# A padded row pitch for the weight stream of a hybrid decoder block on eight cores

### What does this kernel compute?

```python
mod = jax.nn.silu(c) @ w_ada[layer] + b_ada[layer]
sh_m, sc_m, gt_m, sh_f, sc_f, gt_f = jnp.split(mod[:, None, :], N_MOD, axis=-1)
h = rmsnorm(x, norm_mix_g[layer]) * (1 + sc_m) + sh_m
proj = h @ w_in[layer]                      # qa, ka, va, qi, ki, wi, qr, kr, vr, gr
att = dsa_attention(qa, ka, va, qi, ki, wi)
ret = retention_group(qr, kr, vr, gr)
x = x + gt_m * (jnp.concatenate([att, ret], axis=-1) @ w_out[layer])
h = rmsnorm(x, norm_ffn_g[layer]) * (1 + sc_f) + sh_f
# peer_ffn: scores from h @ w_pq, 16 experts of 16384 for each token and head,
# then sum of gate * gelu(u_emb[e] . h) * v_emb[e]
x = x + gt_f * peer_ffn(h, w_pq[layer], sub_keys[layer], u_emb[layer], v_emb[layer])
return rmsnorm(x, norm_final_g)
```

### What was edited?

Each row of `stream` gets 64 floats (256 bytes) of zeros behind it, so that in memory a row begins 8448 bytes after the one before it. The transfers read the first 2048 floats of each row only. Their number, their order, the bytes that they move and where these land in SBUF stay. The gathers and every other input stay.

```diff
 UNIT = 2048
+PITCH = UNIT + 64
...
-                sp.dma_start(unit(n)[:], stream[n]).then_inc(slot_loaded[n % RING], 16)
+                sp.dma_start(unit(n)[:], stream[n, :, 0:UNIT]).then_inc(slot_loaded[n % RING], 16)
...
+    def pitched(w):
+
+        return np.pad(w, [(0, 0)] * (w.ndim - 1) + [(0, PITCH - UNIT)])
+
...
-        "stream": np.concatenate([source[part] for part in STREAM]),
+        "stream": pitched(np.concatenate([source[part] for part in STREAM])),
```

### What did one profiled run look like?

One profiled execution on the slowest core, in us unless ns is written; L12 is line 12 of the kernel. 1 busy time (PEld: TensorE's weight loads), 2 busy tenths in 40 slices (PEclk: granted clock), 3 DMA queues, 4 the chain that ended last, 5 costly groups with the idle time before them and its releaser, 6 DMA issues.

```text
span 284.4 us, 3558 instructions; the slowest of 8 cores (282.5 to 284.4 us)
## 1 busy us (share of the span) xinstructions
PE 172.2 (61%) x1423; PEld 78.8 (28%) x1423; DVE 137.4 (48%) x356; ACT 38.1 (13%) x94; POOL 42.4 (15%) x46
## 2 busy tenths in 40 slices
PE   0694696996699999995558452347533433433433
PEld 0561165443343446553143121111000000000000
DVE  0333023069971889904030858707454445445552
ACT  2340030000103100123002013101000000000020
POOL 3000000000000000000000274115763233500000
PEclk9999568999799999998559955555555555555555
DMA  6999999999999999999999999999999999999950
GB/s 154 310 343 328 344 333 336 347 345 345 331 348 330 316 350 331 350 333 335 348 324 347 350 343 325 343 324 335 351 334 346 341 332 334 349 332 338 303 199 20
DMA packets 13551, 91.21 MB, mean 321 GB/s; under 512 B 1664, under 2 KB 1936, under 8 KB 3040
## 3 DMA queue, kind: packets, MB, share of 16 engines
q1 hardware_dynamic: 7920, 54.87, 56.7%
q0 software_dynamic: 5328, 33.90, 35.2%
q10 hardware_dynamic: 288, 2.23, 2.8%
HBM read 90.86 MB, written 0.13 MB: 320 GB/s over the span
## 4 chain that ended last, share of the span: by engine, by line
DMA 61%; PE 22%; DVE 6%; issue 4%; SPq 4%; POOL 3%; POOLq 0%; ACT 0%; DVEq 0%
DMA ring<-stream 37%; PE ps L800 14%; DMA ring<-experts,eid 12%; DMA ring<-experts,half_id 11%; SPq L300 4%; DVE ring L520 3%; PE ps L765 1%; PE ps L1026 1%; POOL ring L323 1%; POOL ring L332 1%; PE ps L790 1%; PE ps L808 1%; PE ps L969 1%; PE ps L853 1%; PE ps L770 1%
## 5 line engine op out<-in xcount | busy, mean ns | idle before, releaser
L1026 PE MATMUL ps<-ring,lhs 128*32 128x256 f32 x256 | 34.6, 631 | 51.2 <-DVE lhs L717 46.0
L323 POOL DMA_INDIRECT ring<-experts,eid x28 | 31.9, 1138 | 193.5 <-DVE eid L673 157.6
L800 PE MATMUL ps<-ring,h 128*128 128x512 f32 x128 | 58.8, 617 | 0.0
L726 DVE CUSTOM_DVE_ANT_0 shared<-ring,shared 128x1024 f32<-128x1024 f32 x32 | 39.3, 1229 | 37.1 <-DMA ring<-experts,eid 34.6
L800 PEld LDWEIGHTS ps<-ring,h 128*128 128x128 f32 x128 | 24.8, 198 | 30.2 <-issue 30.1
L765 PE MATMUL ps<-ring,c_col 128*32 128x256 f32 x192 | 19.3, 550 | 20.8 <-DMA ring<-stream 20.8
L1026 PEld LDWEIGHTS ps<-ring,lhs 128*32 128x32 f32 x256 | 7.3, 140 | 78.5 <-issue 69.8
L520 DVE CUSTOM_DVE_ANT_0 ring<-ring,c_row 128x1024 f32<-128x1024 f32 x24 | 27.8, 1219 | 0.1
L437 ACT ACTIVATE gelus<-dots 128x1 f32<-128x1 f32 x32 | 6.4, 202 | 74.4 <-DVE dots L726 74.4
L339 ACT ACTIVATE shared<-ps 128x512 f32<-128x512 f32 (+1 forms) x16 | 7.8, 516 | 62.9 <-PE ps L808 24.9
L765 PEld LDWEIGHTS ps<-ring,c_col 128*32 128x32 f32 x192 | 6.8, 142 | 32.3 <-DMA ring<-stream 25.5
(11 more groups left out here) (203 smaller groups left out, 165.5 us busy)
## 6 DMA issues: line engine op xcount, KB each, us to landing
ring<-stream SPq DMA_DIRECT2D x52, 1024.0 KB, 32.1
h<-xT ACTq DMA_DIRECT2D x1, 1152.0 KB, 8.7
h<-keys_in ACTq DMA_DIRECT2D x1, 1024.0 KB, 12.0
ring<-experts,eid POOLq DMA_INDIRECT x28, 34.1
kiwi<-kiwi_in POOLq DMA_DIRECT2D x1, 288.0 KB, 11.4
tab<-tables SPq DMA_DIRECT2D x1, 192.0 KB, 27.3
ring<-experts,half_id POOLq DMA_INDIRECT x8, 32.8
out<-wide_junk SPq DMA_DIRECT2D x1, 128.0 KB, 1.7
```

Of the source, the lines that this page charges most:

```text
L323: pool.indirect_dma_start(out=unit(n)[:], out_offset=None, in_=experts, in_offset=bass.IndirectOffsetOnAxis(ap=eid[:, j:j + 1], axis=0)).t ...
L726: e.tensor_tensor_reduce(u_prod, unit(n)[:, 0:D], h_spread, 1.0, 0.0, ALU.mult, ALU.add, dots[:, j:j + 1]).then_inc(dot_ready, 1)
L800: last = e.matmul(ps[:, banks[c], :], h[:, k, P * c:P * c + P], block_w, start=(k == 0), stop=(k == KC - 1))
L1026: last = e.matmul(ps[quarter(dq), EXPERTS, 0:DQ], lhs[j % LHS_RING][:], unit(n)[:, first:first + DQ], start=(j == 0), stop=(j == N_GATHERS ...
```

### How fast was the old version?

| | before |
|---|---|
| median of 3 runs | 287.45 us (286.73 to 287.67) |
| time of the profiled execution | 286.62 us |
| its span (core 2, the slowest) | 284.4 us |
| spans of the 8 cores | 282.5 to 284.4 us |
| TensorE busy (matmul) | 172.2 us (61%) |
| VectorE busy | 137.4 us (48%) |
| bytes moved by DMA, mean rate | 91.21 MB, 321 GB/s |
| HBM read | 90.86 MB |
| largest reading of the 40 slices | 354 GB/s |
| `ring<-stream` on the chain that ended last | 37% |

### What was predicted before the run?

The prediction took the kernel to be bound by its loads: 54.5 MB of stream at 338 GB/s are 161 us before and after, so the time stays at about 287.3 us. It gave 287.2 us, range 281.5 to 290.5 us.

### Did it help?

About level: a run takes 0.3% less time than it did.

| | before | after |
|---|---|---|
| median of 20 runs | 287.5 us (286.45 to 288.54) | 286.62 us (285.88 to 287.22) |
| ratio | | 0.997, 95% interval 0.9956 to 0.9984 |
| time of the profiled execution | 286.62 us | 286.81 us |
| spans of the 8 cores | 282.5 to 284.4 us | 282.3 to 284.6 us |

The change makes the kernel 0.3% faster, 0.9 us of 287.5. The interval excludes no change, and its middle lies on the border between "within 0.3%" and "faster by over 0.3%". The two profiled executions do not show the gain: the one of after is 0.2 us longer. So the traces are read here for what stayed, and the 0.9 us has to be looked for in the timed runs. Some executions have one die slower than the other and are left out of every comparison; in this document that concerns only the kernel with rows 524288 bytes apart, of whose five runs three are left out.

What follows compares the result with a forecast made beforehand.

Steps and rivals of the forecast that it cites:

- within 0.3%: Case of the whole kernel's time staying within 0.3% of before; chance 0.47.
- faster by over 0.3%: Case of the whole kernel getting more than 0.3% faster; chance 0.32.
- no change in speed as the likeliest case: Whole kernel: time within 0.3% of before, at about 287.3 us; chance 0.47.
- That the loads bind the kernel: From 10 us on: DMA engines busy 0.99 to 1.00 of each stretch, stream at 337 to 339 GB/s.
- That the change moves no byte and no packet: Stream loads: no byte or packet removed or added; only the start of each row moves.
- That the rate is a common ceiling: Stream and gather loads: both held to one rate, 21.3 and 21.2 GB/s an engine.
- That the ceiling doesn't ask where a row begins: Stream loads: new row starts leave the rate at 338 GB/s, 161 us before and after.
- The size of the term: Stream loads: 54.5 MB at 338 GB/s take 161 us before and after the change.
- The fast rival: Stream: new pitch spreads crowded rows, 354 GB/s, 154 us, kernel near 280 us; faster by over 0.3% had chance 0.32.
- The slow rival: Stream: gaps cost as if read, 3.1% or 5.0 us more, 292.5 us; slower by over 0.3% had chance 0.21.

### Why was the prediction right, and in which step it wasn't?

The prediction was 287.2 us, with no change in speed as the likeliest case; the measured time is 286.62 us, 0.3% below the 287.5 us of before (interval of the ratio 0.9956 to 0.9984).

**That the loads bind the kernel: right.** On the slowest core the 16 DMA engines are busy for 0.98 to 1.00 of every stretch from 10 to 250 us, before and after, at 334 to 342 GB/s.

**That the change moves no byte and no packet: right.** Both traces have 7920 packets and 54.87 MB on the stream's queue.

**That the rate is a common ceiling: right, and it is the main cause of the outcome.** The ceiling lies in something that cores share, by the signs a pair of neighbours. The same kernel on one core alone moved 420 GB/s in place of 338 and took 241.2 us in place of 290.3 on the same chip. With all eight cores at work the mean packet of the stream took 383.5 ns before and 383.2 ns after the change: new addresses did not raise what the cores have to share, and so the time hardly moved. On four cores, 0 to 3 by the names in the trace, the rate was still 337 to 343 GB/s, so it is no ceiling of the whole chip. With rows 524288 bytes apart the rates of cores 0 and 1 went up and down together, and so did those of 2 and 3, 4 and 5, 6 and 7 (correlation 0.97 to 0.99), and those of no other two.

**That the ceiling doesn't ask where a row begins: wrong.** This is the step that failed. It was argued from the gathered rows, which lie scattered and move at 340 GB/s, as fast as the rows that touch. Three other distances between rows show what that comparison couldn't. With 8256 bytes the kernel was 1.1% slower, with 12288 bytes 0.3% faster, and with 524288 bytes 9 to 11% slower, the stream of its slowest core at 234 to 291 GB/s. Scattered rows are one pattern of addresses, and they stand for no other. The change happened to choose a distance that does no harm: the forecast came out near because this distance matters little, not because none does, and to that extent by luck.

**The size of the term: 0 us forecast for the gain of the new starts, 0.9 us measured.** The gain is small, but on eight cores it comes again: the changed kernel gave ratios of 0.997 and 0.9977 on two chips, each interval below 1. Touching rows in a tensor of the padded size gave 1.0022, so it belongs to the gaps between rows and not to the tensor's size. A gap of 4096 bytes gives as much as one of 256. What it helps isn't shown: single traces don't resolve it, and on four cores the padded kernel was 0.26% slower than the one with touching rows (285.8 us against 285.07 us).

**The fast rival, 280 us by 354 GB/s: it didn't come.** It took the largest reading of one slice for a rate that a whole stage could hold. What lifted the rate was a core alone (420 GB/s); none of the other addresses did.

**The slow rival, 292.5 us by gaps that cost as if they were read: wrong.** With a gap of half a row the same rule asks for 368 us, and the kernel took 289.83 us where before took 290.37. A gap as such cost nothing. What cost something was the start of the rows: 3.2 us where three rows of four begin off the multiples of 256 bytes, and 27 to 31 us where they lie 524288 bytes apart. In the first case the DMA engines lost the time between their packets: their busy share fell from 1.00 to 0.98 while the mean packet kept its length. In the second the packets grew, from a mean of 389 to 458 ns.

### What carries over to other kernels?

Where all DMA engines are busy, look at the durations of single packets before asking what a layout can give: if most run at the engine's full pace and some take much longer, the loads wait for something shared, and one run on one core alone tells its size. A change of addresses that keeps rows long and on a grid of 256 bytes was worth some tenths of a per cent here (8448 and 12288 bytes), but a large power of two between the rows of a transfer can cost a tenth of the time (524288 bytes). Evidence from one pattern of addresses doesn't cover another; before a layout is called harmless, its own distance has to be run.

### What did the runs show of the hardware that was not expected?

- Rows 8256 bytes apart, three of four of which start off the multiples of 256 bytes, cost 2 to 3% of the rate on the slowest core (324 against 334 GB/s, 327 against 335) and 1.7% over all cores, although the mean packet is no longer, 389.1 against 389.3 ns.
- Rows 524288 bytes apart take the stream to 234 GB/s in one stretch of 50 us with busy DMA engines. The Trainium skill, DMA: Bandwidth & Descriptors, section Latency and other measured facts, reports losses at large powers of two and advises padding: for its copies 164 GB/s at 2 MiB where 214 are full, but 207 at 512 KiB. The loss agrees in kind, and here it is already large at 512 KiB.
- In that same kernel neighbours move in step: 296 and 295 GB/s for cores 0 and 1 from 60 to 110 us, 234 and 232 for cores 2 and 3, 291 and 291 for cores 4 and 5, 257 and 256 for cores 6 and 7.
- The same kernel took 285.8 to 290.4 us by chip, 1.6%, five times the effect of the change. Only kernels on the same chip can be compared at this size.
- In the first 10 us of the kernel before, one core of each of the pairs 0 and 1, 2 and 3, 4 and 5, 6 and 7 got less than the other. These are the lines of cores 2 and 3:

```profile
0.00:10.00 10.00, 1.88 (x9) 1.91 (x10) 3.22 (x15) 2.00 (x3) 2.78 (x10) 1.00 0.73 192
...
0.00:10.00 10.00, 4.57 (x32) 4.14 (x32) 3.23 (x15) 2.78 (x4) 2.77 (x10) 1.00 0.79 229
```

They moved 192 and 229 GB/s, and one core alone 308 GB/s in its first 10 us. This fits the pairs that the kernel with rows 524288 bytes apart shows.
